# A two-layer attention trunk on eight cores: root, constants and sinks moved, and the second layer's rotation shared between ScalarE and VectorE

**Profiler page.** The page is one execution under the profiler, slowest core; times in us unless marked ns, Lnnn a source line. Parts: engine busy times, 40 slices in busy tenths (PEclk is TensorE's granted clock), DMA queues, the critical chain, the costliest instruction groups (busy, mean ns, idle before and its releaser), DMA issues.

```text
span 540.8 us, 8206 instructions; the slowest of 8 cores (532.2 to 540.8 us)
## 1 busy us (share of the span) xinstructions
PE 491.0 (91%) x2908; PEld 425.7 (79%) x2908; DVE 359.5 (66%) x679; ACT 282.3 (52%) x672; POOL 161.6 (30%) x195
## 2 busy tenths in 40 slices
PE   2969979999999999999988898989999897797996
PEld 2969769899898998998956576757786797796874
DVE  3599425557476758451189878797537799958764
ACT  4563262434334344422197977697617634666732
POOL 0445302314132414131034543346010066632000
PEclk9979998999999999999999999999999999989899
DMA  7766867536457384258998994100760356823132
GB/s 202 235 226 201 206 200 252 187 104 191 142 178 250 108 256 137 58 141 175 249 216 198 289 224 90 57 22 29 234 248 6 112 144 213 234 97 118 40 116 78
DMA packets 51674, 87.36 MB, mean 162 GB/s; under 512 B 8306, under 2 KB 30962, under 8 KB 51634
## 3 DMA queue, kind: packets, MB, share of 16 engines
q1 hardware_dynamic: 51634, 86.85, 56.2%
HBM read 68.01 MB, written 16.38 MB: 156 GB/s over the span
## 4 chain that ended last, share of the span: by engine, by line
PE 64%; DVE 17%; ACT 6%; DMA 4%; issue 4%; SPq 2%; POOL 2%; DVEq 0%; ACTq 0%; POOLq 0%
PE bank L937 33%; PE bank L1322 6%; DMA in_w_raw<-in_w_in 3%; DVE da_neg_max L1181 3%; DVE stock L1900 2%; PE bank L1578 2%; PE bank L1577 2%; PE bank L1576 2%; PE bank L1303 2%; DVE heads L1913 2%; PE bank L106 2%; PE bank L108 2%; PE bank L107 2%; DVE da_first L1220 2%; PE bank L1284 1%
## 5 line engine op out<-in xcount | busy, mean ns | idle before, releaser
L729 POOL TENSOR_TENSOR in_stage<-in_direct,in_rotated 128x256 f32<-128x256 f32 (+1 forms) x36 | 33.3, 925 | 146.8 <-DVE in_rotated L822 135.7
L937 PE MATMUL bank<-in_hn_lo,stock 128*128 128x256 f32 x256 | 73.6, 287 | 0.0
L641 ACT ACTIVATE in_rounded<-in_stage 128x256 fp32r<-128x256 f32 (+1 forms) x36 | 15.2, 423 | 103.7 <-POOL in_stage L729 94.0
L1181 DVE TENSOR_REDUCE da_neg_max<-bank 128x1 f32<-128x512 f32 (+1 forms) x96 | 49.8, 572 | 11.1 <-PE bank L1288 7.5
L937 PE MATMUL bank<-in_hn_hi,stock 128*128 128x256 f32 x256 | 51.1, 297 | 4.5 <-DVE in_u L763 4.5
L1084 POOL TENSOR_SCALAR da_second<-da_second,da_weight 128x512 f32<-128x512 f32 (+2 forms) x48 | 30.3, 652 | 82.9 <-DVE da_weight L1212 82.9
L937 PE MATMUL bank<-stock,in_hn_lo 128*128 128x512 f32 x128 | 50.7, 396 | 0.0
L937 PEld LDWEIGHTS bank<-in_hn_lo,stock 128*128 128x128 f32 x256 | 50.0, 195 | 0.1
L937 PE MATMUL bank<-second_home,stock 128*128 128x256 f32 x256 | 47.5, 282 | 0.0
L106 PE MATMUL bank<-hn_hi,stock 128*128 128x256 f32 (+1 forms) x144 | 43.3, 301 | 3.9 <-DVE stock L1900 2.2
L937 PEld LDWEIGHTS bank<-in_hn_hi,stock 128*128 128x128 f32 x256 | 42.9, 202 | 4.8 <-DVE stock L570 4.7
(11 more groups left out here) (244 smaller groups left out, 1372.3 us busy)
## 6 DMA issues: line engine op xcount, KB each, us to landing
in_w_raw<-in_w_in SPq DMA_DIRECT2D x23, 512.0 KB, 5.2
raw<-in_w_in SPq DMA_DIRECT2D x18, 512.0 KB, 4.5
stock<-k SPq DMA_DIRECT2D x32, 256.0 KB, 9.3
in_xt<-in_xt SPq DMA_DIRECT2D x28, 256.0 KB, 4.1
in_x_rows<-in_x_rows SPq DMA_DIRECT2D x12, 512.0 KB, 5.6
k<-in_rounded SPq DMA_DIRECT2D x32, 128.0 KB, 4.3
k<-in_stage SPq DMA_DIRECT2D x32, 128.0 KB, 3.9
v<-in_stage SPq DMA_DIRECT2D x16, 256.0 KB, 4.8
```

The costliest lines, as they stand in the source:

```text
L641: act.activation(rounded[r % ROUNDS][:, 0:n], stage[i % STAGES][:, 0:n].bitcast(F32), ACT.Copy).then_inc(rounded_ready, 1)
L729: pool.tensor_tensor(stage[i % STAGES][:, 0:n].bitcast(F32), direct[r % 2][:, 0:n], rotated[r % 2][:, 0:n], ALU.add).then_inc(roped, 1)
L937: mm = pe.matmul(bank, still, moving, start=(k == 0 and n_pass == 0), stop=(k == KT - 1 and n_pass == 2))
L1181: top = dve.tensor_reduce(neg_max[u % 2][:, m, span:span + 1], s_bank[s % 4][:, inside:inside + keys], AX.X, ALU.max, negate=True)
```

**Old kernel.**

- time, median of 3 runs: 544.16 us (543.98 to 548.3)
- profiled execution: 542.54 us, span of the slowest core (core 3) 540.8 us
- spans of the eight cores: 532.2 to 540.8 us
- busy share of the span: TensorE 91%, VectorE 66%, ScalarE 52%, GpSimd 30%
- chain that ended last: TensorE 64%, VectorE 17%, ScalarE 6%, DMA 4%, issue 4%
- mean granted clock of core 3: 0.979

**Computes.**

```python
def apply_rope(x, cos, sin):
    x1, x2 = jnp.split(x, 2, axis=-1)
    rot = jnp.concatenate([-x2, x1], axis=-1)
    return x * c + rot * s

def layer_ab(h, ...):                      # layer 0
    q, k, v, u, gate = split(h @ w_in)
    q, k = apply_rope(q), apply_rope(k)
    a = diff_attention(q, k, v, lam)       # chunk-causal, two softmaxes
    a = rmsnorm(a, subln) * (1.0 - lambda_init)
    b = multiscale_pool(u, pool_w, pool_scale)
    return (concatenate([a, b]) * silu(gate)) @ w_out

def layer_c(h, ...):                       # layer 1
    q, k, v, gate = split(h @ w_in)
    q, k = apply_rope(q), apply_rope(k)
    o = swa_sinks(q, k, v, sinks)          # m = max(max(s), sink); p = exp(s - m)
                                           # p / (sum(p) + exp(sink - m))
    return (o * silu(gate)) @ w_out

def reference(x, ...):                     # (1, 2048, 1024), f32
    for i in range(2):
        hn = rmsnorm(h, norm_pre[i])
        h = h + rmsnorm(layer_i(hn), norm_post[i])
```

**Change tried.** Five edits. In the first stage the loads of two weight pieces go ahead of chunks of the next block, the splits of steps 0 and 1 ahead of the chunk's rounding (ScalarE) and rest (VectorE), and the root of block 0, with what VectorE takes with it, comes in step 0. The ten loads of constants, issued together in step 9, are issued in seven groups in steps 11 to 17. The sinks of layer 1 are prepared by VectorE in the output projection of layer 0. In layer 1 ScalarE writes the four shifted quarters of a rotation, scaled and signed, and VectorE multiplies them in one instruction by the sine; ScalarE's program has a step's weight split ahead of that. Queries are rounded three steps after their product, not two.

```diff
-    roots_at = {1: 0, 5: 1, at["v", 1, 1]: 2} | ...
+    constants_at = {11 + n: n for n in range(7)}
+    roots_at = {5: 1, at["v", 1, 1]: 2} | ...
...
             load_tables(0)
-            for n in range(CHUNKS0, CHUNKS0 + XTS):
+            load_piece(RAWS)
+            load_chunk(CHUNKS0)
+            load_piece(RAWS + 1)
+            for n in range(CHUNKS0 + 1, CHUNKS0 + XTS):
                 load_chunk(n)
-            loaded_pieces = RAWS
+            loaded_pieces = RAWS + 2
...
-                if i == 9:
-                    sp.dma_start(lam_in[:], ...)      # and seven more loads
-                    sp.wait_ge(zeroed, 5)
-                    for name in ("halo_hi", "halo_lo"):
-                        sp.dma_start(d[name]..., c.mask_all...)
+                if i in constants_at:
+                    load_constant(constants_at[i])    # the same ten, one or two a step
...
 ScalarE, first stage
                 if i >= 1 and ropes(i - 1):
                     round_off(i - 1)
+                if i <= 1:
+                    for piece in split_at[i]:
+                        split(piece)
                 if i in chunk_at:
                     chunk_hi(chunk_at[i])
+                    if i == 0:
+                        roots(0)
                     if chunk_at[i] < BY_ROWS * CHUNKS0:
                         chunk_square(chunk_at[i])
...
-                for piece in split_at.get(i, ()):
+                for piece in split_at.get(i, ()) if i > 1 else ():
                     split(piece)
...
 VectorE, first stage
                 if i <= 1:
-                    chunk_lo(chunk_at[i])
-                if i in (0, 1):
                     for piece in split_at[i]:
                         split_rest(dve, piece, w_lo_ready)
-                if i == 2:
+                    chunk_lo(chunk_at[i])
+                if i == 0:
                     take_u(0)
                     take_u(1)
                     scale_table(0)
...
 layer 1
-    LEAD, LAG = 4, 2
+    LEAD, LAG = 4, 3
+        rounded_at = {}
+        for r, i in enumerate(rope_steps):
+            rounded_at.setdefault(min(i + LAG, GATE1_STEP + 1), []).append(r)
...
+            def shift_halves(r):                      # ScalarE
+                i = rope_steps[r]
+                n, bank = width(i), step_bank(i)
+                factor = 1.0 if i == K1_STEP else HD ** -0.5
+                act.wait_ge(product, i + 1)
+                if r >= 2:
+                    act.wait_ge(roped, r - 1)
+                for src, dst, sign in ((0, 32, 1), (32, 0, -1), (64, 96, 1), (96, 64, -1)):
+                    last = act.activation(rotated[r % 2][dst:dst + 32, 0:n], bank[src:src + 32, 0:n], ACT.Copy, scale=sign * factor)
+                last.then_inc(shifted, 1)
...
                 if kind == "step":
+                    for r in rounded_at.get(n, ()):
+                        first(r)
+                    if n < FIRST_SLOT_AFTER:
+                        split(n + LEAD)
+                    if n in rope_steps:
+                        shift_halves(rope_steps.index(n))
...
-                    if n - LAG in rope_steps:
-                        first(rope_steps.index(n - LAG))
...
+                dve.wait_ge(shifted, r + 1)           # VectorE
                 dve.scalar_tensor_tensor(direct[r % 2][:, 0:n], bank[:, 0:n], factor, cos[:, tok], ALU.mult, ALU.mult)
-                for src, dst, sign in ((0, 32, 1), (32, 0, -1), (64, 96, 1), (96, 64, -1)):
-                    rot = dve.scalar_tensor_tensor(rotated[r % 2][dst:dst + 32, 0:n], bank[src:src + 32, 0:n], sign * factor,
-                                                   sin[src:src + 32, tok], ALU.mult, ALU.mult)
-                rot.then_inc(rotations, 1)
+                dve.tensor_tensor(rotated[r % 2][:, 0:n], rotated[r % 2][:, 0:n], sin[:, tok], ALU.mult).then_inc(rotations, 1)
...
-                    if n == V1_STEP:
-                        take_sinks()
+                    if n == V1_STEP:
+                        dve.wait_ge(c.sinks_ready, 2)
```

More of the change, by code:

```diff
@@ L281, in input_projection @@
     column_copy_at = {7: 0, 9: 1}
-    roots_at = {1: 0, 5: 1, at["v", 1, 1]: 2} | {last_step[b - 1]: b for b in range(3, CORES)}
+    constants_at = {11 + n: n for n in range(7)}
+    roots_at = {5: 1, at["v", 1, 1]: 2} | {last_step[b - 1]: b for b in range(3, CORES)}
     tables_at = {5: 1, at["v", 1, 1]: 2} | {last_step[b - 1]: b for b in range(3, CORES)}
@@ L446, in load_tables, with load_constant @@
                 sp.dma_start(table_tile(b), a["rope_own"] if b == 0 else a["rope"][b - 1]).then_inc(tables_loaded[b % 2], 16)
+            def load_constant(n):
+                if n == 0:
+                    sp.dma_start(lam_in[:], a["diff_lambda"].rearrange("a n d -> a (n d)").to_broadcast([P, 4 * HD])
+                                 ).then_inc(loaded, 16)
+                elif n == 1:
+                    sp.dma_start(subln_in[:], a["diff_subln"].rearrange("a p -> p a")).then_inc(loaded, 16)
+                    sp.dma_start(c.pool_scale[:], a["pool_scale"].rearrange("a (g p) -> p (a g)", p=P),
+                                 allow_slow_non_contiguous=True).then_inc(loaded, 16)
+                elif n == 2:
+                    sp.dma_start(c.sinks[:], a["c_sinks"].to_broadcast([P, HEADS1])).then_inc(loaded, 16)
+                    sp.dma_start(c.hidden[:], a["hidden"]).then_inc(loaded, 16)
+                elif n == 3:
+                    sp.dma_start(hide_first[:], a["hide_first"]).then_inc(loaded, 16)
+                    sp.dma_start(edges[:], a["pool_edge"]).then_inc(loaded, 16)
+                elif n == 4:
+                    sp.dma_start(c.pool_w[:], a["pool_w"]).then_inc(loaded, 16)
+                    sp.wait_ge(zeroed, 5)
+                else:
+                    halo = d[("halo_hi", "halo_lo")[n - 5]]
+                    sp.dma_start(halo.rearrange("p a m q -> p (a m) q")[:, :, HALO:2 * HALO],
+                                 c.mask_all[HD:P, 0:HALO].bitcast(F32).unsqueeze(1).to_broadcast([HD, HEADS, HALO])).then_inc(loaded, 16)
             def store_query(i):
@@ L507, in run_sync @@
                     load_token_rows(b, t)
-                if i == 9:
[L509 to L518, removed]
-                    sp.wait_ge(zeroed, 5)
-                    for name in ("halo_hi", "halo_lo"):
-                        sp.dma_start(d[name].rearrange("p a m q -> p (a m) q")[:, :, HALO:2 * HALO],
-                                     c.mask_all[HD:P, 0:HALO].bitcast(F32).unsqueeze(1).to_broadcast([HD, HEADS, HALO])).then_inc(loaded, 16)
+                if i in constants_at:
+                    load_constant(constants_at[i])
                 if i in reload_tables:
@@ L1507, in run_vector @@
                     w_rest(dve, n, w_ready)
+            for half in range(2):
+                rows = slice(half * HD, (half + 1) * HD)
+                own = c.sinks[rows].rearrange("p (k u m) -> p k u m", k=2, m=2)[:, :, :, half]
+                dve.tensor_copy(c.sink[rows], own)
+                dve.tensor_scalar(c.neg_sink[rows], own, -1.0, None, ALU.mult).then_inc(c.sinks_ready, 1)
             dve.wait_ge(rows_loaded, 16 * NT + 32)
@@ L1676, in layer1 @@
         wt_lo = [sb(f"wt_lo{r}", [P, UN * P], F32R) for r in range(2)]
-        neg_sink, sink = sb("neg_sink", [P, 2, UN]), sb("sink", [P, 2, UN])
+        neg_sink, sink = c.neg_sink, c.sink
         small = {n: [sb(f"{n}{r}", [P, UN]) for r in range(4)]
@@ L1692, in layer1 @@
         ss, ln, rstd = sb("ss", [P, NT, 4]), sb("ln", [P, NT]), sb("rstd", [P, NT])
-        tables, gain_loaded = c.tables1_loaded, c.sem("l1_gain_loaded")
+        tables = c.tables1_loaded
         w_hi_ready, w_ready, product = c.sem("l1_w_hi_ready"), c.sem("l1_w_ready"), c.product1
+        shifted = c.sem("l1_shifted")
         rotations, roped, doubled = c.sem("l1_rotations"), c.sem("l1_roped"), c.sems("l1_doubled", 3)
@@ L1699, in layer1 @@
         gate_copied, gate_ready = c.sem("l1_gate_copied"), c.sem("l1_gate_ready")
-        sinks_ready = c.sem("l1_sinks_ready")
         scores, maxed, capped, floored, exped = (c.sem("l1_" + n) for n in ("scores", "maxed", "capped", "floored", "exped"))
@@ L1759, in run_sync @@
             sp.wait_ge(w_ready, STEPS - RAWS - NEXT + 1)
-            sp.dma_start(g_post[:], bcast_row(a["norm_post"][1], DM)).then_inc(gain_loaded, 16)
+            sp.dma_start(g_post[:], bcast_row(a["norm_post"][1], DM)).then_inc(tables, 16)
             for t, (at, rows) in enumerate(TOKENS1):
@@ L1800, in run_gpsimd @@
                         add(rope_steps.index(n))
-                    if n - LAG in rope_steps:
-                        rest(rope_steps.index(n - LAG))
+                    for r in rounded_at.get(n, ()):
+                        rest(r)
                 elif kind == "slot" and 1 <= n <= BATCHES:
@@ L1882, in run_scalar @@
                         split_y(1)
-                elif kind == "split":
```

(6 more changed lines are left out.)

1 line of the change is left out of this document (removed).

**After the run.** New time over old: 1.0203, so slower.

| | before | after |
|---|---|---|
| time, median | 544.07 us (541.64 to 548.3, 4 runs) | 554.75 us (552.2 to 558.14, 4 runs) |
| profiled execution, span of its slowest core | 542.54 us, 540.8 us (core 3) | 553.61 us, 551.8 us (core 6) |
| spans of the eight cores | 532.2 to 540.8 us | 542.7 to 551.8 us |
| mean granted clock of the cores | 0.976 to 0.985 | 0.954 to 0.968 |

The changed kernel is slower, by a ratio of 1.0203 (95% interval 1.0156 to 1.025). The forecast was 536.7 us. In the first four experiments, on another chip than the later ones, cores 0 to 3 had a granted clock near 0.91 in every execution, those of the kernel before too, and the others near 0.98 in nearly all, so the times of that series stand only beside each other (558.46 us for the kernel before), and its stretches are read from cores 4 to 7. The later experiments are called the second series here.

A forecast was written before the change was run, and what follows sets the result against it. TensorE was taken to set the end through short stalls in three places; gains of 3 (start) + 2.5 (constants) + 2 (second layer) = 7.5 us take 544.2 to 536.7 us, range 531.5 to 541.5 us.

The forecast's parts named there:

- Layer 1, the steps' sums by engine: Second layer's query steps: VectorE falls from 3.4 to about 2.1 us, ScalarE and GpSimd become the limit; 2 us gained.
- That work taken off the fullest engine is a gain: Second layer: VectorE needs 3.4 us a query step against TensorE's 2.9; relieving it is part of the 2 us gain.
- The rounding, three steps old: Second layer: puts the last rest needed by the first scores behind one more sum; counted within the 2 us gain.
- The sinks: Second layer: they hold VectorE from 440.58 to 442.76; TensorE's stalls up to first scores are 4.4 us, gain 2 us.
- The start: First stage: earlier load and root end TensorE's 4.50 us stall; 3 us counted, since part returns as a wait.
- the constants: Their loads hold SyncE from 59.34 to 66.84; issuing one group at a time should give back 2.5 us.
- TensorE's wait for u: At the start TensorE stands 4.50 us before 32.22, held by VectorE's take of u, which needs the root.
- the wait for the diagonal: Near 80 us TensorE loses 3.2 us to the diagonal, as stores wait behind the constants.
- the fourth chunk's rest on VectorE: At the start, 38.42 to 40.37, it stays in the way, moving forward by about 4 us only.
- The other side: First scores 3 us later, a new start stop costs as much, constants' gain lost: 547 us; over 1% slower 0.04.

The follow-up runs named there:

- the first four experiments: Changed kernel with layer 1 as before 555.26 us, weight load ahead of copies 565.22, shift ahead of split 562.31, rounding two steps old 569.87; kernel before 558.46 us.
- the later ones: Changed kernel with shifts first 542.5 us, shifts and value copy first 541.12, unedited 546.92; kernel before with first-stage edits alone 540.79; kernel before 539.31 or 539.2 us.

**Why the prediction was wrong.**

The forecast was 536.7 us with 0.72 for faster; measured were 554.75 us against 544.07 us, ratio 1.0203 (1.0156 to 1.025). Measured a second time it was 546.92 against 539.2 us, ratio 1.013 (1.0078 to 1.0182).

The main cause is the rotation in layer 1. From the third product of layer 1 to the first scores TensorE took 31.5 us before and 39.9 us after (medians over the cores), and with only the rotation and the rounding put back as they were 29.1 us: these two edits cost 10.8 us. About half of it, 5.1 us, is that ScalarE's program has a weight's split ahead of the four shifted quarters: with the shift ahead of the split, and nothing else different, the stretch took 34.8 us. The other half stayed in every order tried: with the shifts and the copy of the values ahead of both the rounding and the split it was 34.5 us, and 541.12 us for the whole kernel against 539.2 us before. In TensorE's rows of core 5 the 10.7 us between 39.7 and 29.0 us are 2.8 us more wait ahead of the first scores, 3.0 us more for the rests of weights, 2.5 us for the copy of the values, and 2.3 us more busy time for the same matmuls, at a granted clock of 0.89 where it was 0.95.

- **Layer 1, the steps' sums by engine: the step that failed.** The prediction added up what each engine does in a query step (VectorE 3.4 us before and 2.1 after, GpSimd 3.1, TensorE 2.9) and took the largest for the pace, with ScalarE and GpSimd as the new limit, to gain 2 us together with the sinks. The sums are about right (the shifts took 1.54 us where 1.4 was counted): VectorE's busy time in the stretch fell from 30.60 to 20.62 us in core 5, and no engine was full after (ScalarE 29.70 of 39.70 us). The pace was set by a loop that none of the sums shows (times of core 5): a split at 444.12, the shift behind it at 445.21, rotation, GpSimd's sum at 447.71, copies that hold SyncE from 449.39, the next weight's load at 452.56, and its split at 457.22, ahead of the next shift. Its turns took 12.87 and 13.10 us for three steps, 4.3 us a step, where TensorE needs about 2.9. With the shift taken out from behind the split the stretch was 5.1 us shorter, so the loop explains about half; with the shifts ahead of the rounding too, where 31 to 33 us were expected if it was all a matter of order, 35.0 us were measured. Moving only the weight load ahead of the copies gave 38.3 us for the stretch: the copies and the rounding then waited in place of the split.
- ScalarE's instructions began in the order of its program in every window read: the product of one step was done by 451.95, and its shift began at 458.30, behind a split that waited 2.58 us for its load. "ACT/DVE/GPSIMD are strict FIFO", says the Trainium skill, "Perfetto Trace Analysis", section "Tensor Engine Instruction (MATMUL, LD_WEIGHTS)"; the trace agrees.
- **That work taken off the fullest engine is a gain.** VectorE was busy 30.60 of 31.50 us, and the prediction gave it 1.3 us a step back. But the rotation then had two engines in a row where it had one: with the shifts and the values' copy at the head of ScalarE's step it still cost 34.5 − 29.1 = 5.4 us, with ScalarE's busy time at 29.61 us where it was 14.15. ScalarE's added work, wherever it stands, is thus the likely other half of the cause, together with the older rounding, which was not taken out in that order. The Trainium skill, "Perfetto Trace Analysis", section "Optimizing Scalar/DVE Operations", says that offloading to ScalarE may make sense where VectorE is saturated; here VectorE was, and the measurement went the other way.
- **The rounding, three steps old.** The prediction charged it to the first scores, one sum later. These did wait longer, 5.04 us where it was 2.17 (core 5). But with rounding put back to two steps alone, the stretch took 42.0 us: in this order the older rounding gives 2.1 us.
- **The sinks: right.** VectorE was held by them for 2.2 us before; two kernels with the rotation as before that differ in the sinks' move and one load's semaphore took 29.1 and 31.5 us for the stretch, 2.4 us less with the sinks moved. The total didn't show it: among the cores with a granted clock near 0.98 the slowest took 537.5 us with the sinks and the first stage's edits, against 536.8 us before.
- **The start and the constants: over-sized.** Forecast were 3 us for the start and 2.5 us for the constants. With these edits alone the mark of matmul 500 (counted from the first product) came after 84.2 us, against 85.3 us, a smaller difference than that between traces with the same first stage (84.2 to 86.0 us), and the ratio was 1.0011 (0.9967 to 1.0054). The stalls had been read in one core, the slowest: TensorE's wait for u was 4.50 us there, and from 1.6 to 4.7 us over the cores, the wait for the diagonal 3.2 us there and 0 to 2.3 us in the others. That core took 92.3 us to matmul 500 where the others took 82.7 to 88.0 us, and with the edits alone it took 82.7 us; but the next slowest core's span was 538.9 us against its 540.8, so mending this one core could give 1.9 us at most. Where the wait for u went, TensorE also met another behind it, the fourth chunk's rest on VectorE (in core 5 of the changed kernel it ended at 36.43 us, and the second block began at 36.53): with the edits alone the second block began at 35.8 us where it was 38.1 us (medians over the cores), behind waits of 2.2 to 4.0 us. The prediction had named that stop and charged too little for it.
- **The other side.** As the strongest way to a loss the prediction named first scores held back by the serial pass over ScalarE, VectorE, GpSimd and the copies. The way was right, but it stood at 3 us; the stretch lost 8.4 us net of the sinks. The losses at the start and from the constants, which it added, did not come: the edits of the first stage alone cost nothing that can be measured. Its 547 us and 0.04 for slower were too little.

Some 3.5 of the 10.7 us between the first medians seem not to be the change's: outside layer 1 the profiled execution had a granted clock of 0.97 in a window where the second measurement of the same kernel had 1.00, and there the loss was 546.38 − 539.2 = 7.2 us (the median without one execution of 554.47 us). What lowered the clock the first time is open.

Open: the 5.4 us that stay with the shifts and the values' copy at the head of the step are, in core 5, 3.3 us of waits for rests of weights, 0.4 us ahead of the first scores and 1.6 us of busy time at a lower clock, but they were not divided by cause between the shifts' time on ScalarE (1.54 us a query), the wait of VectorE for them (13.5 us in 7 waits) and the older rounding; the shifts without the older rounding were not run in that order.

**What to carry to other kernels.**

Before work is moved from a full engine to an emptier one, write down what its new place in that engine's program waits for, and follow it through buffers and loads until it comes back to itself: a turn's length divided by the steps it moves on is the pace, whatever the busy sums say. Work on fresh results of TensorE belongs ahead of instructions that wait for a load, and even there a second engine in the chain has a price (5.4 us of 29.1 here). A stall of the slowest core is a gain only if the other cores have it as well and if the next thing that they need isn't late too. And a wait of TensorE can cost more than its length: part of the same matmuls ran at a lower granted clock here (2.3 of 10.7 us).

**What the runs showed of the hardware.**

Four shifted copies of 32 partitions by 256 from a bank to memory took ScalarE 1.54 us together, 0.385 us each. The Trainium skill, "ScalarE: Activation LUTs", section "What ACT_TABLE_LOAD costs", gives 186 ns + 0.833 ns an element for an instruction with immediate scale and bias, with about 93 ns of overlap between neighbours; 4 × (186 + 213) − 3 × 93 ns makes an estimate of 1.3 us, and the trace shows 0.2 us more: each of the four took 0.376 us (median), 1.50 us in sum, so they did not overlap.

A quarter of a tile is no cheaper than a whole one. On ScalarE four copies of 32 partitions by 320 took 1.76 us, 0.44 us each, and one copy of 128 partitions by 320, also from a bank, 0.44 us. On VectorE four products on 32 partitions by 256 took 1.72 us (0.43 each) before, and one on 128 partitions by 256 0.42 us.

The granted clock fell beside long waits of TensorE, though not beside each. In core 5 of the changed kernel it was 1.00 in 5 us with 4.96 us busy and 0.76 in the next 5 us with 2.53 us busy. With the shifts and the values' copy moved to the head of ScalarE's step it was 1.00 for three windows of 5 us in which TensorE was busy throughout, 0.95 in the next with 1.48 us busy, and 0.70 in the one behind, in which TensorE was busy for all 5.00 us. From 437 to 442 us of the changed kernel TensorE was busy for 2.97 us, and the clock stayed at 1.00, there and in the next 5 us.

A load's way from issue to use is long beside a step: SyncE took 3.13 us to issue four copies of one query (2.3 to 2.4 us for most others) and began the weight's load at 452.56, and the split that waited for it began at 457.22, 4.7 us later.
